# A two-layer encoder step: the last products, norm statistics, residual, normalising and final stores in halves of 512 columns, and an earlier start of the output projection

## The chip, the core and the metric

The kernel runs on one core of a Trainium2 chip. What counts is the device time of one execution in microseconds (us); the times below are medians of several executions. A profile is one execution taken apart instruction by instruction, with times counted from the start of its span.

## What is computed

Two layers work on 256 prompt tokens and 128 sample tokens (8 sequences of 16), each token a row of 1024 numbers. A layer has three parts; each is a norm, a large product and a gated residual, and every residual needs the whole row of a token before the next norm can begin:

```
def encoder_layer(x, c, ..., w_f1_in, w_f1_out, w_f2_in, w_f2_out, w_in, ..., w_out):
    mod = jax.nn.silu(c) @ w_ada + b_ada
    sh1, sc1, ga1, sh2, sc2, ga2, sh3, sc3, ga3 = [m[:, None, :] for m in jnp.split(mod, 9, axis=-1)]
    h = rms_norm(x, gains[0]) * (1 + sc1) + sh1
    x = x + MACARON_W * ga1 * rms_norm(swiglu(h, w_f1_in, w_f1_out), gains[1])
    h = rms_norm(x, gains[2]) * (1 + sc2) + sh2
    y, rows = token_mixing(h, ..., w_in, w_gate, b_gate, g_gla, w_out)
    x = x + ga2 * rms_norm(y, gains[3])
    h = rms_norm(x, gains[4]) * (1 + sc3) + sh3
    x = x + MACARON_W * ga3 * rms_norm(swiglu(h, w_f2_in, w_f2_out), gains[5])
    return x, rows
```

`token_mixing` holds three kinds of attention (stick-breaking, gated linear, top-k sparse); their outputs are put side by side and multiplied by `w_out`. All inputs and outputs are float32.

## The kernel before

**Engines and order.** The order of every engine's instructions is written out by hand, in one block per engine, and semaphores (`x_normed`, `y_done`, ...) tie the blocks together. An engine works strictly in its own order: what stands behind a waiting instruction waits too. TensorE (PE) multiplies; ScalarE (ACT) squares, takes roots and makes the high parts of the operands; VectorE (DVE) gates, adds, normalises and makes the low parts; SyncE (SP) starts the weight loads and the final stores; GpSimd (POOL) starts the loads of the modulation weights `w_ada` and some stores.

**Products.** A float32 product is made from a high and a low part of each operand: three matmuls, high by high, high by low, low by high. Weights come in units of 2048 columns per partition in two buffers; ACT makes `w_hi`, DVE makes `w_lo`. The first unit of the next product goes to buffers of its own, `first_hi` (ACT, `split_first_hi`) and `first_lo` (DVE, `split_first_lo`). PE reports every unit it has used in `unit_used`.

**The boundary.** The rest of this text calls a boundary the stretch from the last products of one part to the first matmul of the next one. There are six: `nth` 0 (after the first feed-forward part), 1 (after the output projection `w_out`) and 2 (after the second feed-forward part) in layer 0 and in layer 1. The last of the six has no product behind it, only the stores. In the last two weight units (`last_two`) PE goes tile by tile, in the order `TILES = (2, 0, 1)`: first the 128 sample tokens, then the two halves of the prompt. The row of a tile, 1024 columns of `y`, lies in two PSUM banks of 512 columns (`y_half`). For each tile, after `y_done`:
- DVE multiplies the right half by the gate (`gate_y`, L1265), and ACT waits for that before it squares the right half (L895); the left half goes the other way round: ACT squares it first (L892), DVE gates it after (L1268). Two sums of squares lie in `stat`.
- ACT takes the root (L899), DVE inverts it (L1270) and makes the new residual `x` in one instruction of 1024 columns (L1272).
- ACT squares the new `x` (L829) and takes the root (L831); DVE inverts it (L1176) and normalises the row (L1178).
- PE transposes the eight chunks of the normed row (L1725, L1731). ACT scales and shifts the prompt columns (`modulate`, L886 and L887), DVE those of the samples: scale (L1210), shift (L1216), high part (L1249), low part (L1251), 1024 columns each, and then the low parts of the prompt columns, one chunk of 128 features at a time (L1257).
PE meanwhile does what is left for the third tile, and quarters of the modulation product (L1755).

**The output projection.** Ahead of boundary 1, ACT and DVE make the operands of `w_out` from the three attentions. PE takes its first unit tile by tile (0, 1, 2) and waits ahead of tile 0 for three signals `mix_lo` (the low parts of the stick-breaking outputs; the third is `mix_low_samples`, L1424). DVE inverts four standard deviations of the gated attention (`invert_gla_std`, L1635), two of them ahead of `mix_low_samples`. Before boundary 1 DVE also copies the gates of the samples from PSUM (`read_gate(1, 1)`, L1301), then makes the low part of the last unit of `w_out` (L1233).

## Time and profile before

| | us |
|---|---|
| median of 3 executions | 1661.43 (1660.7 to 1661.66) |
| the profiled execution | 1660.62 |
| its span, first to last instruction | 1659.0 |
| PE busy | 1593.5 |
| DVE busy | 813.0 |
| ACT busy | 580.0 |

The profiled execution is 0.8 us below the median; its span is 1.6 us shorter than its time. PE is busy for 96% of the span, so all that can be won on the other engines lies in the 65.5 us in which PE stands still and in the stretches in which its clock is low. The mean granted clock of PE over the span was 0.987 of full speed; full is 2.4 GHz, and the only other level in the rows is half of it, 1.2 GHz.

### The profile page before, as it was taken

What the parts mean: (1) busy time and instruction counts of PE and PEld (TensorE: products, weight loads), DVE (VectorE), ACT (ScalarE), POOL (GpSimd) and SP (SyncE); (2) the same over time, 40 slices, a digit from 0 to 9 for tenths busy, and PEclk for the clock granted to TensorE, in tenths of its full rate; (3) what the DMA queues carried; (4) which work ended last, traced back from release to release, by engine and by line L of the source; (5) the groups of instructions that cost most, each with busy time, mean ns of one, the idle gap of its engine ahead of it and who ended that gap; (6) DMA issues with size and microseconds to landing.
All of it is one profiled execution on the core that took longest, in us unless ns stands there. A gap on an engine that the chain in (4) does not pass through costs nothing.

```text
span 1659.0 us, 25807 instructions
## 1 busy us (share of the span) xinstructions
PE 1593.5 (96%) x10150; PEld 1450.5 (87%) x10150; DVE 813.0 (49%) x1147; ACT 580.0 (35%) x781; POOL 151.5 (9%) x227
## 2 busy tenths in 40 slices
PE   4999999989998899999999999999999988999998
PEld 2999998879987799998879999987999868999986
DVE  3433442358667634443364444335675775444424
ACT  3322222363454522222262222224535534222222
POOL 5000000010332000000010000000105210000000
PEclk7999999999999999999999999999999999999999
DMA  9577744653345477444557744355533263444432
GB/s 349 179 239 233 232 127 152 222 146 103 102 132 180 125 228 228 127 126 147 185 177 228 229 127 126 127 180 176 153 114 112 72 229 85 124 127 124 136 125 77
DMA packets 252694, 266.01 MB, mean 160 GB/s; under 512 B 11679, under 2 KB 216605, under 8 KB 252610
## 3 DMA queue, kind: packets, MB, share of 16 engines
q1 hardware_dynamic: 230512, 183.52, 36.8%
q0 software_dynamic: 22080, 81.26, 14.2%
q8 instruction: 61, 1.00, 0.2%
q14 instruction: 23, 0.19, 0.0%
q10 hardware_dynamic: 18, 0.04, 0.0%
HBM read 258.70 MB, written 6.09 MB: 160 GB/s over the span
## 4 chain that ended last, share of the span: by engine, by line
PE 86%; DVE 6%; ACT 3%; DMA 2%; DVEq 1%; SPq 1%; issue 1%; ACTq 0%
PE ps L1792 19%; PE ps L1794 19%; PE ps L1793 19%; PE ps L1837 7%; PE ps L1839 7%; PE ps L1841 7%; PE ps L1755 2%; DVE x L1272 1%; DMA w_raw<-in_w_ffn_in_dram 1%; DMA w_ada_g<-in_w_ada_dram 1%; ACT square_out L829 1%; SPq L508 1%; DMA w_raw<-in_w_in_dram 0%; PE ps L1854 0%; DVE gate_tok L1178 0%
## 5 line engine op out<-in xcount | busy, mean ns | idle before, releaser
L1792 PE MATMUL ps<-act_hi,w_hi 128*128 128x384 f32 x1696 | 572.7, 338 | 0.0
L1794 PE MATMUL ps<-act_hi,w_lo 128*128 128x384 f32 x1696 | 567.3, 334 | 0.0
L1793 PE MATMUL ps<-act_lo,w_hi 128*128 128x384 f32 x1696 | 566.9, 334 | 0.0
L1233 DVE TENSOR_TENSOR w_lo<-w_raw,w_hi 128x2048 fp32r<-128x2048 f32 x158 | 363.7, 2302 | 234.9 <-ACT w_hi L874 206.5
L1792 PEld LDWEIGHTS ps<-act_hi,w_hi 128*128 128x128 f32 x1696 | 318.4, 188 | 10.3 <-issue 9.9
L874 ACT ACTIVATE w_hi<-w_raw 128x2048 fp32r<-128x2048 f32 x128 | 245.3, 1917 | 227.5 <-PE ps L1841 226.8
L1793 PEld LDWEIGHTS ps<-act_lo,w_hi 128*128 128x128 f32 x1696 | 318.6, 188 | 0.0
L1794 PEld LDWEIGHTS ps<-act_hi,w_lo 128*128 128x128 f32 x1696 | 318.4, 188 | 0.0
L927 ACT ACTIVATE silu_g<-ps 128x384 f32<-128x384 f32 x88 | 43.3, 492 | 552.2 <-PE ps L1794 552.2
L1309 DVE TENSOR_TENSOR hid_f<-silu_g,ps 128x384 f32<-128x384 f32 x88 | 48.8, 554 | 381.8 <-ACT silu_g L927 381.8
L1837 PE MATMUL ps<-w_hi,hid_hi 128*128 128x512 f32 x528 | 164.2, 392 | 0.0
L1839 PE MATMUL ps<-w_hi,hid_lo 128*128 128x512 f32 x528 | 163.2, 390 | 0.0
L1841 PE MATMUL ps<-w_lo,hid_hi 128*128 128x512 f32 x528 | 162.7, 389 | 0.0
L1839 PEld LDWEIGHTS ps<-w_hi,hid_lo 128*128 128x128 f32 x528 | 99.4, 188 | 20.9
L1841 PEld LDWEIGHTS ps<-w_lo,hid_hi 128*128 128x128 f32 x528 | 99.3, 188 | 20.9
L1837 PEld LDWEIGHTS ps<-w_hi,hid_hi 128*128 128x128 f32 x528 | 98.5, 188 | 19.4
L861 ACT ACTIVATE w_hi<-w_raw 128x2048 fp32r<-128x2048 f32 x30 | 57.5, 1918 | 1.9 <-PE ps L1841 1.9
L681 POOL DMA_DIRECT2D w_ada_g<-in_w_ada_dram x16 | 11.4, 714 | 486.6 <-PE ps L1841 476.5
L1315 DVE TENSOR_TENSOR hid_lo<-hid_f,hid_hi 128x384 f32 (+1 forms) x88 | 49.1, 558 | 10.9
L691 POOL DMA_DIRECT2D w_ada_sb<-in_w_ada_dram x32 | 23.1, 723 | 282.3 <-PE ps L1755 280.1
L1792 PE MATMUL ps<-act_hi,first_hi 128*128 128x384 f32 x96 | 34.7, 361 | 12.6 <-DVE act_lo L1257 12.6
L1755 PE MATMUL ps<-w_ada_sb,silu_cT 128*32 128x256 f32 x752 | 45.7, 382 | 0.0
(386 smaller groups left out, 1437.3 us busy)
## 6 DMA issues: line engine op xcount, KB each, us to landing
w_raw<-in_w_ffn_in_dram SPq DMA_DIRECT2D x176, 512.0 KB, 5.1
w_ada_sb<-in_w_ada_dram POOLq DMA_DIRECT2D x45, 1024.0 KB, 7.1
w_raw<-in_w_ffn_out_dram SPq DMA_DIRECT2D x88, 512.0 KB, 4.1
w_raw<-in_w_in_dram SPq DMA_DIRECT2D x46, 512.0 KB, 4.7
w_ada_g<-in_w_ada_dram POOLq DMA_DIRECT2D x16, 1024.0 KB, 5.5
w_raw<-in_w_out_dram SPq DMA_DIRECT2D x16, 512.0 KB, 5.9
w_ada_g<-in_w_ada_dram SPq DMA_DIRECT2D x5, 1024.0 KB, 11.8
w_ada_s<-in_w_ada_dram POOLq DMA_DIRECT2D x3, 1024.0 KB, 9.7
```

Source lines behind the costliest of these rows:

```text
L861: act.activation(w_hi[slot][:], w_raw[slot][:], ACT.Copy).then_inc(hi_ready.sem, 1)
L874: act.activation(w_hi[slot][:], w_raw[slot][:], ACT.Copy).then_inc(hi_ready.sem, 1)
L1233: dve.tensor_tensor(w_lo[slot][:], w_raw[slot][:], w_hi[slot][:].bitcast(F32), ALU.subtract).then_inc(lo_ready.sem, 1)
L1309: dve.tensor_tensor(hid_f32[:], silu_g[:, s % 2, :], ps[:, IN_BANK[s % 2] + 1, 0:N], ALU.mult)
L1315: dve.tensor_tensor(hid_lo[:, chunk, :], one, hid_hi[:, chunk, :].bitcast(F32), ALU.subtract).then_inc(hidden_ready.sem, 1)
L1755: m = pe.matmul(ps[32 * g:32 * g + 32, bank, 0:256], silu_cT[:, 2 * q + k, :], w_ada_slot[slot][:, k, 256 * g:256 * g + 256], start=(q + k ...
L1792: pe.matmul(out, w, a, start=first, stop=False)
L1793: pe.matmul(out, w, al, start=False, stop=False)
L1794: return pe.matmul(out, wl, a, start=False, stop=last)
L1837: pe.matmul(y_half(tile, half), a, w_hi[slot][:, cols[half]], start=first, stop=False)
L1839: pe.matmul(y_half(tile, half), al, w_hi[slot][:, cols[half]], start=False, stop=False)
L1841: m = pe.matmul(y_half(tile, half), a, w_lo[slot][:, cols[half]], start=False, stop=last)
```

## The change

- **Last products.** In the last unit, `last_products` makes the left 512 columns of a tile first (six matmuls into one bank, then `y_left_done`), and then the right ones (six into the other bank).
- **Statistics.** ACT squares the left half after `y_left_done` and the right half after `y_done`; DVE gates each half after ACT has squared it. The sum of squares of the new `x` is taken in two halves too, and the sum of the left half and the epsilon is made by DVE (`X_LEFT_MEAN`).
- **Residual and normalising.** Both are two instructions of 512 columns, each with a signal of its own; PE transposes the left four chunks after `x_left_normed`.
- **Samples.** At boundary 1 of both layers, and at the start of layer 0, DVE makes the samples' scale, shift, high and low parts in halves (`split_all_by_halves`), with the chunks of the prompt between the steps of the right half. At boundary 1 the transposed right half goes to bank 7 instead of 5, because the next product writes bank 5. The boundaries 0 and 2 keep the steps of 1024 columns.
- **Output projection.** The banks of the stick-breaking outputs are moved, so that tile 0 waits for two signals `mix_lo` and tile 1 for the third; the second `invert_gla_std` comes after `mix_low_samples`, inside the loop over the heads; the low part of the last unit of `w_out` is made ahead of `read_gate(1, 1)`.
- **Waits split by pair of heads.** PE waits for `keep_ready` and `wt_ready` two heads at a time.
- **Stores.** Each of the three final stores is made in two halves.

The core of the diff:

```diff
                 def sum_y(nth, k):
-                    wait_y(act, l, nth, k)
+                    act.wait_ge(y_left_done.sem, y_left_done.at(l, TT * nth + k + 1))
                     act.activation(square_out[:, 0:512], y_half(TILES[k], 0), ACT.Square, scale=float(D) ** -0.5,
                                    accum_out=st(k, LEFT_SUM)).then_inc(y_left_squared.sem, 1)
-                    act.wait_ge(y_right_gated.sem, y_right_gated.at(l, TT * nth + k + 1))
+                    wait_y(act, l, nth, k)
...
                 def sum_new_x(nth, k):
+                    act.wait_ge(x_left_ready.sem, x_left_ready.at(l, TT * nth + k + 1))
+                    act.activation(square_out[:, 0:512], x[:, TILES[k], 0:512], ACT.Square, scale=float(D) ** -0.5,
+                                   accum_out=st(k, X_LEFT_SUM)).then_inc(x_left_squared.sem, 1)
                     act.wait_ge(x_ready.sem, x_ready.at(l, TT * nth + k + 1))
-                    sum_x(k)
+                    act.activation(square_out[:, 512:1024], x[:, TILES[k], 512:1024], ACT.Square, scale=float(D) ** -0.5,
+                                   accum_out=st(k, X_SUM))
+                    act.drain()
+                    act.wait_ge(x_left_mean.sem, x_left_mean.at(l, TT * nth + k + 1))
+                    act.activation(st(k, X_STD), st(k, X_SUM), ACT.Sqrt, bias=st(k, X_LEFT_MEAN)).then_inc(x_std.sem, 1)
...
                 def norm_new_x(nth, k):
+                    dve.wait_ge(x_left_squared.sem, x_left_squared.at(l, TT * nth + k + 1))
+                    dve.tensor_scalar(st(k, X_LEFT_MEAN), st(k, X_LEFT_SUM), EPS, None, ALU.add).then_inc(x_left_mean.sem, 1)
                     dve.wait_ge(x_std.sem, x_std.at(l, TT * nth + k + 1))
...
+                def split_all_by_halves(nth):
+                    shift_half(nth, 0)
+                    high_half(0)
+                    low_half(0)
+                    split_prompt(nth, 0)
+                    if nth == 2:
+                        scale_half(nth, 1)
+                    split_prompt(nth, 1)
+                    shift_half(nth, 1)
+                    split_prompt(nth, 2)
+                    high_half(1)
+                    split_prompt(nth, 3)
+                    low_half(1)
+                    for f in range(4, KD):
+                        split_prompt(nth, f)
...
                 mix_low_prompts(1)
                 invert_gla_std(0)
-                invert_gla_std(1)
                 mix_low_samples()
...
+                split_lo(U_WOUT + 3, (U_WOUT + 3) % 2)
                 read_gate(1, 1)
-                split_lo(U_WOUT + 3, (U_WOUT + 3) % 2)
...
+                    def last_products(k):
+                        tok, slot = slice(TILES[k] * P, (TILES[k] + 1) * P), (u + 1) % 2
+                        for half in range(2):
+                            out = y_half(TILES[k], half)
+                            for kc in range(2):
+                                a, al = src_hi[:, chunks[1] + kc, tok], src_lo[:, chunks[1] + kc, tok]
+                                cols = slice(kc * 1024 + half * 512, kc * 1024 + half * 512 + 512)
+                                pe.matmul(out, a, w_hi[slot][:, cols], start=False, stop=False)
+                                pe.matmul(out, a, w_lo[slot][:, cols], start=False, stop=False)
+                                m = pe.matmul(out, al, w_hi[slot][:, cols], start=False, stop=(kc == 1))
+                            if half == 0:
+                                m.then_inc(y_left_done.sem, 1)
+                        return m
...
-                pe.wait_ge(mix_lo.sem, mix_lo.at(l, 3))
+                pe.wait_ge(mix_lo.sem, mix_lo.at(l, 2))
                 for tile in (0, 1, 2):
+                    if tile == 1:
+                        pe.wait_ge(mix_lo.sem, mix_lo.at(l, 3))
```

DVE at a boundary, first tile (`gate_tok` holds the gate and then the gated row), before:

```order
L1265 TENSOR_TENSOR gate_tok<-ps,gate_tok 128x512 [waits y_done]
L1267 TENSOR_SCALAR stat<-stat 128x1 [waits y_left_squared]
L1268 TENSOR_TENSOR gate_tok<-ps,gate_tok 128x512
L1270 RECIPROCAL stat<-stat 128x1 [waits y_std]
L1272 SCALAR_TENSOR_TENSOR x<-gate_tok,stat,x 128x1024
L1176 RECIPROCAL stat<-stat 128x1 [waits x_std]
L1178 TENSOR_SCALAR gate_tok<-x,stat 128x1024
```

The same place after:

```order
L1326 TENSOR_SCALAR stat<-stat 128x1 [waits y_left_squared]
L1327 TENSOR_TENSOR gate_tok<-ps,gate_tok 128x512
L1329 TENSOR_TENSOR gate_tok<-ps,gate_tok 128x512 [waits y_right_squared]
L1331 RECIPROCAL stat<-stat 128x1 [waits y_std]
L1334 SCALAR_TENSOR_TENSOR x<-gate_tok,stat,x 128x512 x2
L1340 TENSOR_SCALAR stat<-stat 128x1 [waits x_left_squared]
L1342 RECIPROCAL stat<-stat 128x1 [waits x_std]
L1346 TENSOR_SCALAR gate_tok<-x,stat 128x512 x2
```

The gate of the right half has moved behind ACT's square of it, and a small addition (L1340) stands between the residual and the root that ACT takes of the new row.

DVE at the output projection (`rstd`, `sumsq`, `scaled` and `last_std` hold the four standard deviations; `act_lo<-ps,act_hi 64x2x128` is `mix_low_samples`), before:

```order
L1635 RECIPROCAL rstd<-rstd 128x384 [waits gla_std]
L1635 RECIPROCAL sumsq<-sumsq 128x384 [waits gla_std]
L1424 TENSOR_TENSOR act_lo<-ps,act_hi 64x2x128 [waits mix_hi]
...
L1233 TENSOR_TENSOR w_lo_56<-w_raw_52,w_hi_54 128x2048 [waits hi_ready]
L1669 TENSOR_TENSOR gla_out<-gla_out,rstd 128x384 [waits gla_gated]
L1669 TENSOR_TENSOR gla_out<-gla_out,sumsq 128x384 [waits gla_gated]
L1640 TENSOR_TENSOR act_lo<-gla_out,act_hi 128x384 [waits gla_hi]
L1635 RECIPROCAL scaled<-scaled 128x384 [waits gla_std]
L1233 TENSOR_TENSOR w_lo_57<-w_raw_53,w_hi_55 128x2048 [waits hi_ready]
```

The same place after:

```order
L1706 RECIPROCAL rstd<-rstd 128x384 [waits gla_std]
L1495 TENSOR_TENSOR act_lo<-ps,act_hi 64x2x128 [waits mix_hi]
...
L1247 TENSOR_TENSOR w_lo_56<-w_raw_52,w_hi_54 128x2048 [waits hi_ready]
L1739 TENSOR_TENSOR gla_out<-gla_out,rstd 128x384 [waits gla_gated]
L1706 RECIPROCAL sumsq<-sumsq 128x384 [waits gla_std]
L1739 TENSOR_TENSOR gla_out<-gla_out,sumsq 128x384 [waits gla_gated]
L1711 TENSOR_TENSOR act_lo<-gla_out,act_hi 128x384 [waits gla_hi]
L1706 RECIPROCAL scaled<-scaled 128x384 [waits gla_std]
L1247 TENSOR_TENSOR w_lo_57<-w_raw_53,w_hi_55 128x2048 [waits hi_ready]
```

The second reciprocal has moved from ahead of `mix_low_samples` to a place between two weight splits.

PE at a boundary, the first tile's transposes and the last products behind them, before and after:

```order
L1841 MATMUL ps<-w_lo_57,hid_hi 128x512 x2
L1725 MATMUL ps<-ident,gate_tok 128x128 [waits x_normed]
L1725 MATMUL ps<-ident,gate_tok 128x128 x7
L1837 MATMUL ps<-w_hi_55,hid_hi 128x512 x2
L1839 MATMUL ps<-w_hi_55,hid_lo 128x512 x2
L1841 MATMUL ps<-w_lo_57,hid_hi 128x512 x2
```

```order
L1942 MATMUL ps<-w_hi_55,hid_lo 128x512
L1794 MATMUL ps<-ident,gate_tok 128x128 [waits x_left_normed,gate_read]
L1794 MATMUL ps<-ident,gate_tok 128x128 x3
L1794 MATMUL ps<-ident,gate_tok 128x128 [waits x_normed]
L1794 MATMUL ps<-ident,gate_tok 128x128 x3
L1940 MATMUL ps<-w_hi_55,hid_hi 128x512
L1941 MATMUL ps<-w_lo_57,hid_hi 128x512
L1942 MATMUL ps<-w_hi_55,hid_lo 128x512
```

The products of two banks in turn have become runs into one bank, and the eight transposes wait in two groups of four.

## Rows read from the trace of the kernel before

**Rows 1.** The page: the chain that ended last, shares of the span by engine.

```profile
PE 86%; DVE 6%; ACT 3%; DMA 2%; DVEq 1%; SPq 1%; issue 1%; ACTq 0%
```

**Rows 2.** PE's waits, whole span: engine, line, releaser: total us, times, longest us.

```profile
PE ps L1792 <- DVE act_lo L1257: 12.6, 6, 4.2
...
PE ps L1725 <- DVE gate_tok L1178: 9.5, 6, 2.7
PE ps L1837 <- DVE w_lo L1233: 7.6, 2, 3.8
...
PE ps L1731 <- DVE spare_tok L1178: 3.7, 5, 0.7
PE ps L1837 <- DVE act_lo L1424: 3.1, 2, 1.6
```

**Rows 3.** The chain in time, boundary 2 of layer 0: start us, us, what.

```profile
841.28 0.70 DVE gate_tok L1265
842.01 0.60 ACT square_out L895
842.75 1.28 ACT L899
844.62 1.30 DVE x L1272
845.94 1.06 ACT square_out L829
847.72 0.76 DVE gate_tok L1178
...
852.42 0.70 DVE gate_tok L1265
...
854.46 1.30 DVE x L1272
...
857.57 0.75 DVE gate_tok L1178
...
859.52 1.23 DVE gate_tok L1216
...
861.59 1.23 DVE act_lo L1251
```

**Rows 4.** Timeline of PE: start us, us, engine line op out<-in xcount [idle before <- releaser].

```profile
848.53 0.33 PE L1725 MATMUL ps<-ident,gate_tok 128*128 128x128 f32 x1 [1.85 <-DVE gate_tok L1178]
```

**Rows 5.** Windows: stretch us, busy (x) of PE PEld DVE ACT POOL, clock, DMA, GB/s.

```profile
40.40:44.20 3.80, 3.80 (x12) 3.80 (x13) 2.29 (x7) 3.80 (x9) 0.00 (x0) 0.50 0.87 348
537.40:542.60 5.20, 5.20 (x12) 4.09 (x13) 2.29 (x1) 1.69 (x1) 0.00 (x0) 0.50 0.74 203
563.60:566.30 2.70, 2.67 (x8) 2.70 (x9) 2.08 (x6) 2.70 (x7) 0.00 (x0) 0.50 0.03 9
1147.30:1150.80 3.50, 3.50 (x14) 3.03 (x13) 2.08 (x4) 0.98 (x3) 0.00 (x0) 0.57 0.02 5
1375.40:1378.90 3.50, 3.49 (x11) 3.50 (x12) 2.48 (x7) 3.50 (x8) 0.00 (x0) 0.52 0.00 0
62.00:70.00 8.00, 8.00 (x47) 8.00 (x47) 2.45 (x2) 0.30 (x1) 1.17 (x2) 1.00 0.86 303
780.00:820.00 40.00, 40.00 (x178) 33.14 (x177) 11.31 (x5) 9.59 (x5) 1.43 (x2) 1.00 0.56 184
```

**Rows 6.** Timeline of ACT and DVE, boundary 1: start us, us, instruction, [idle before <- releaser].

```profile
537.18 1.91 ACT L867 ACTIVATE first_hi<-w_raw 128x2048 fp32r<-128x2048 f32 x1 [7.89 <-DMA w_raw<-in_w_ffn_in_dram]
...
539.12 2.29 DVE L1238 TENSOR_TENSOR first_lo<-w_raw,first_hi 128x2048 fp32r<-128x2048 f32 x1 [1.88 <-ACT first_hi L867]
542.88 0.69 DVE L1265 TENSOR_TENSOR gate_tok<-ps,gate_tok 128x512 f32<-128x512 f32 x1 [1.46 <-PE ps L1841]
...
1352.45 2.29 DVE L1238 TENSOR_TENSOR first_lo<-w_raw,first_hi 128x2048 fp32r<-128x2048 f32 x1 [2.39 <-ACT first_hi L867]
```

**Rows 7.** Timeline at the end: start us, us, instruction, [idle before <- releaser].

```profile
1654.72 1.28 DVE L1272 SCALAR_TENSOR_TENSOR x<-gate_tok,stat,x 128x1024 f32<-128x1024 f32 x1
```

More of the change, by code:

```diff
@@ L587, in _ @@
             for k, tile in enumerate(TILES):
-                sp.wait_ge(x_ready.sem, x_ready.at(LAST, 2 * TT + k + 1))
                 dst = T["y_prompt"][0, tile * P:(tile + 1) * P, :] if tile < 2 else T["y_sample"].rearrange("b s d -> (b s) d")
-                sp.dma_start(dst, x[:, tile, :]).then_inc(y_stored, 16)
-            sp.wait_ge(y_stored, 16 * TT)
+                for ready, cols in ((x_left_ready, slice(0, 512)), (x_ready, slice(512, 1024))):
+                    sp.wait_ge(ready.sem, ready.at(LAST, 2 * TT + k + 1))
+                    sp.dma_start(dst[:, cols], x[:, tile, cols]).then_inc(y_stored, 16)
+            sp.wait_ge(y_stored, 2 * 16 * TT)
         @block.gpsimd
@@ L1263, in gate_y @@
                     gate = gate_tok[:, tile // 2, :]
-                    wait_y(dve, l, nth, k)
-                    dve.tensor_tensor(own_tok[tile][:, 512:1024], y_half(tile, 1), gate[:, 512:1024], ALU.mult).then_inc(y_right_gated.sem, 1)
                     dve.wait_ge(y_left_squared.sem, y_left_squared.at(l, TT * nth + k + 1))
@@ L1268, in gate_y @@
                     dve.tensor_tensor(own_tok[tile][:, 0:512], y_half(tile, 0), gate[:, 0:512], ALU.mult)
+                    dve.wait_ge(y_right_squared.sem, y_right_squared.at(l, TT * nth + k + 1))
+                    dve.tensor_tensor(own_tok[tile][:, 512:1024], y_half(tile, 1), gate[:, 512:1024], ALU.mult)
                     dve.wait_ge(y_std.sem, y_std.at(l, TT * nth + k + 1))
@@ L1720, in _, with transpose_samples @@
             pe.matmul(ps[:, 7, 384:408], head, ident[0:24, 0:24], start=True, stop=True).then_inc(head_tr.sem, 1)
-            def transpose_samples():
-                for f in range(KD):
-                    m = pe.transpose(ps[:, 4 + f // 4, (f % 4) * P:(f % 4 + 1) * P], own_tok[2][:, f * P:(f + 1) * P], ident[:])
-                m.then_inc(sample_tr.sem, 1)
+            def transpose_samples(banks=SAMPLE_BANKS, chunks=range(KD)):
+                for f in chunks:
+                    m = pe.transpose(ps[:, banks[f // 4], (f % 4) * P:(f % 4 + 1) * P], own_tok[2][:, f * P:(f + 1) * P], ident[:])
+                return m
             def transpose_prompts(t, chunks):
@@ L1860, in products @@
                         for kc in range(2):
-                            m = tile_products((u + n) % 2, TILES[k], src_hi, src_lo, chunks[n] + kc, kc, False, n == 1 and kc == 1)
+                            m = tile_products((u + n) % 2, TILES[k], src_hi, src_lo, chunks[n] + kc, kc, False, False)
+                        return m
+                    def last_products(k):
[10 more added lines that the diff above has]
+                                m.then_inc(y_left_done.sem, 1)
                         return m
```

109 lines of the change are left out of this document (74 added, 35 removed).

## The prediction

> **What bounds the kernel now.** The chain of waits comes first, by engine [rows 1]: PE has 86% of it, DVE and ACT together 9%. PE is busy for 1593.5 of 1659.0 us, and the change takes no matmul away, so it can win only where PE stands still or where its clock is low. PE's own waits [rows 2] say where it stands still because of this code: 12.6 us ahead of the first matmul of a product (6 times, the longest 4.2 at the start), 9.5 ahead of the first tile's transposes (6 times, at most 2.7; 1.85 at the boundary shown here [rows 4]), 3.7 ahead of the second tile's, 7.6 for the low part of the last `w_out` unit (2 times 3.8), 3.1 for `mix_low_samples` (2 times 1.6). That is 36.5 us. The chain in time through one boundary [rows 3] shows the first tile go from 841.28 to the transposes at 848.53 [rows 4] and the last tile from 852.42 past 862.8, ACT and DVE taking turns and each waiting for the other's whole row. Last, the windows [rows 5] show where PE worked at 1.2 GHz: half the length of such a stretch is lost, so 1.9 us at the start, 2.6 from 537.4 (after a wait of 3.8), 1.3 from 563.6, 1.7 from 1147.3 and 1.7 from 1375.4 (after another 3.8).
>
> **First tile, each boundary.** Before, ACT's right square starts 0.73 after the left one (841.28 to 842.01 [rows 3]). Now the left half is done six matmuls early, 6 x 0.225 = 1.35 us (178 matmuls in 40 us [rows 5]), so the left square is over when the right half is ready: -0.73. From the residual's start to the end of the square of the new row it is 844.62 to 847.0; with halves of about 0.65, DVE and ACT overlap by one half: -0.4. The first four transposes wait for half a normed row, -0.35, but the last four for the whole. Products behind them start 1.2 us earlier. PE was idle for 1.85 there, so PE itself is no bound. At boundary 0 of layer 0 the idle time is 2.7, since `first_lo` held DVE's gate back and with it ACT's right square; ACT no longer waits for that gate: 2.0 there.
>
> **Last tile, each boundary.** Its gate starts at 852.42 and the residual at 854.46, 2.04 later. New: the right square waits only for PE (0.7), the right gate waits behind it (0.65) and the reciprocal behind that (0.25): 1.65, so -0.4. Here the change adds a wait. ACT's root of the second tile's new row needs the left sum that DVE adds (L1340), and DVE comes to it only behind the third tile's residual. ACT's squares of the third tile are queued behind that root, and PE's last transposes wait for them. By the rows' durations ACT comes free some 0.8 later relative to the residual than now. Net: the last normed row is complete 0.4 later relative to `y_done` than before. So a boundary keeps 1.2 - 0.4 = **0.8 us** (boundary 2 of layer 0), **1.6** at boundary 0 of layer 0. At boundary 0 of layer 1 the transposes and last products run in the low stretch from 1147.3, which came after a wait like the one shown [rows 4]; with that wait down to about 0.6 I take the clock to stay at 2.4 GHz: 0.8 + 1.6 = **2.4**.
>
> **Samples in halves.** The four DVE steps after the normed row take 858.3 (857.57 + 0.75) to 862.8 [rows 3]: 4.5 us. In halves the first matmul needs half of each, 0.7 + 0.7 + 0.45 + 0.65: 2.5, and behind both stands the same prompt chunk. That is -2.0 at boundary 1. The right half's steps lie between the chunks; DVE then makes a chunk in about 1.1 us and PE uses one in 6 x 0.17 = 1.0 (47 matmuls in 8 us [rows 5]), so I give back 0.3 in all. At the start of layer 0 the scale is already made; shift, high and low halve: -1.4. PE is in the low clock there, and a start 1.4 earlier may or may not bring the rise of the clock forward: **1.4**, ends 0.7 and 3.3.
>
> **Output projection and boundary 1.** PE starts tile 0 1.5 us earlier (it no longer waits for `mix_low_samples`). The low part of the last unit is ready about 3.6 earlier: DVE no longer waits for the second gate transposes. So PE ends its products early. But the next part's `first_hi` waits for a weight load until 537.18 and DVE is in `first_lo` until 541.4, in layer 1 until 1354.7 [rows 6]; the DMA engines are full there, and the load's bytes and those ahead of it are unchanged. I take the landing as unchanged; the reciprocal now stands ahead of the split that frees the buffer, which may make it 1.6 later, and the earlier stores may make it 0.8 earlier. Layer 0: DVE was idle for 1.46 before the first gate (541.4 to 542.88) and the clock was low; now it gates at once: residual -1.9, transposes -2.6. Layer 1: DVE was busy, so only -0.4 and -0.7: -1.1. PE now stands idle for some 4.0 and 4.6 us ahead of these transposes. After both waits of 3.8 the rows show a low clock, so I charge the last products 1.7 us each. Then the last tile (+0.4), the samples (-2.0), and the low stretch at the start of the next product, which cost 1.3 and 1.7 after waits of 3.8; that wait is now 2.4, longer than one that brought the clock down (1.85) and shorter than one that did not (2.7), so half: -0.7 and -0.9. Layer 0: 2.6 - 1.7 - 0.4 + 2.0 + 0.7 = **3.2**. Layer 1: 1.1 - 1.7 - 0.4 + 2.0 + 0.9 = **1.9**.
>
> **The end.** Last residual at 1654.72 for 1.28 us [rows 7]; the same steps give it 0.75 earlier. The span ends at 1659.0, 3.0 behind it; the last store now holds half the bytes. No row has a store of that size; it saves between nothing and half the 3.0, and I take 0.25: **1.0** in all. The Trainium skill (DMA: Bandwidth & Descriptors, "Anatomy of one DMA") puts a fixed part of about 2.0 us ahead of a part that goes with the bytes, which would save 0.6 here and make the sum 0.35 larger.
>
> **Costing nothing:** the moved banks, the split waits for pairs of heads (DVE's scans hold PE there), the two extra starts of stores (SP is idle).
>
> Sum: 1.4 + 1.6 + 3.2 + 0.8 + 2.4 + 1.9 + 1.0 - 0.3 = **12.0 us**. The profiled execution took 1660.6, the median is 0.8 above; the difference goes to the median: 1661.4 - 12.0 = **1649.4 us**.
>
> **Rivals.**
> *The clock stays up at boundary 1.* If the idle 4.0 and 4.6 do not lower it (or the load lands earlier), 3.4 and the other half of the next stretch, 1.6, come back: 17.0, 1644.4. Against: both waits of 3.8 lowered it. For: one wait of 2.7 did not.
> *Halves cost more than they give.* A 512-column gate takes 0.70, a 1024-column shift 1.23 [rows 3], so a cut costs 0.17 where both halves are on the path. If two or three cuts and the new wait of ACT each lie on the path, 0.8 more per boundary at five boundaries: gain 8.0, 1653.4. This is also what a rule gives: the Trainium skill (VectorE: DVE Perf Modes, "The TRN2 errata") has a fixed cost paid by every instruction anew, against which it wants operands of at least 512 elements. The rows agree in size, 0.17; but most second halves here run beside ACT or PE.
> *Runs into one bank stall PE: slower.* 36 matmuls per boundary, 216 in all, now accumulate six times running into one bank instead of two in turn. If each then took what it takes in the low clock (0.43 us, 12 in 5.2, instead of 0.225 [rows 5]), that is 216 x 0.21 = 45 us, net 33 slower: 1694. It decides from 12.0 / 216 = 0.055 us per matmul on. Against it: the first products of every part run all their matmuls into one bank, 0.170 us for 384 columns, per column no dearer than 0.225 for 512 in turn [rows 5].
> *The late load, or a step that is hidden.* If the load at boundary 1 comes 1.6 later in both layers, 3.2 less: 1652.6. If in addition the shortened waits only move into later ones, less than 3.3 is left.
>
> **How the numbers follow.** The forecast (9 to 15 us) 0.60; clock stays up 0.14; halves dearer or late load 0.19; nearly nothing left 0.04; slower 0.03. From the terms' ends, the range of 8 in 10 is a gain of 7 to 18.5: 1643 to 1654.5. Measurements of this kernel tell 0.2%, 3.3 us, from no change: faster 0.93, same 0.04, slower 0.03.
>
> **What would show it.** PE's waits: ahead of the first tile's transposes down to about 0.7 at boundaries 0 and 2, but up to 4 at boundary 1; ahead of the first matmul at boundary 1 from 3.8 to about 2.4; for the last `w_out` low part from 3.8 to 1.4. Windows: a low clock behind the transposes of boundary 1, none at boundary 0 of layer 1. `first_hi` still released by the load at boundary 1. Six matmuls into one bank in 1.36 us. I am wrong if the load lands at another time, or if the last tile's chain loses more than 0.4.

## The result, and the profile after

| | before | after |
|---|---|---|
| median, 14 executions each | 1661.55 us (1659.96 to 1664.52) | 1657.63 us (1655.57 to 1659.31) |
| the profiled execution | 1660.62 | 1656.61 |
| its span | 1659.0 | 1655.0 |
| PE busy | 1593.5 | 1602.8 |
| mean granted clock | 0.987 | 0.989 |

The ratio is 0.9976 (95% interval 0.9968 to 0.9985): 3.9 us faster, where 12.0 (1661.4 to 1649.4) were forecast, and outside the range of 1643 to 1654.5. The first number to look at is PE's busy time: it rose by 9.3 us, though no matmul was added and the mean clock is slightly higher. Here are the rows that answer to [rows 2] and [rows 1], PE's waits over the whole span and the page's chain by engine:

```profile
PE ps L1861 <- DVE act_lo L1270: 9.5, 6, 2.9
PE ps L1794 <- DVE gate_tok L1346: 8.9, 5, 4.0
...
PE ps L1800 <- DVE spare_tok L1346: 3.2, 5, 0.7
...
PE ps L1794 <- DVE gate_tok L1192: 2.2, 1, 2.2
...
PE ps L1940 <- DVE w_lo L1247: 1.4, 1, 1.4
```

```profile
PE 86%; DVE 7%; ACT 2%; DMA 2%; issue 1%; DVEq 1%; SPq 1%; ACTq 0%
```

The wait ahead of a product fell from 12.6 to 9.5, that for the last low part of `w_out` from 7.6 to 1.4, that for `mix_low_samples` (3.1) is gone from PE's longest waits; ahead of the first tile's transposes it is 8.9 + 2.2 against 9.5. These sum to 36.5 before and 25.2 after: the waits did shrink, by 11.3. The boundary of [rows 3] and [rows 4], boundary 2 of layer 0, in the chain in time (start us, us, what):

```profile
838.10 0.60 ACT square_out L902
...
838.86 1.28 ACT L906
...
840.73 0.76 DVE x L1334
841.51 0.72 ACT square_out L911 x2
842.24 0.57 ACT square_out L914
...
843.54 0.50 DVE gate_tok L1346
844.04 0.14 issue
844.17 1.06 PE ps L1794 x8
...
851.04 0.08 DVE stat L1340
851.14 0.30 ACT stat L918
```

The transposes come 0.50 us after the last product's end instead of 1.85. The addition at L1340 stands in the chain ahead of ACT's root, as the forecast had it. So where does the time go? The start of the first matmul of each product, from PE's timeline of the three kernels, tells it (the third column is the changed kernel with nothing but the addresses of the buffers restored, run 5 below):

| first matmul of | before | after | after, same addresses |
|---|---|---|---|
| layer 0, first part | 40.37 | 38.80 | 38.87 |
| token mixing | 350.34 | 349.34 | 346.92 |
| second feed-forward part | 563.63 | 559.43 | 556.12 |
| layer 1, first part | 863.30 | 859.17 | 853.55 |
| token mixing | 1163.13 | 1158.73 | 1150.75 |
| second feed-forward part | 1375.41 | 1370.34 | 1361.21 |
| end of the span | 1659.0 | 1655.0 | 1644.6 |

From 563.63 to 863.30 the kernel before takes 299.67, the changed one 299.74, though its boundary at the end of that stretch is shorter. The windows view, the same 40 us in the middle of that part's output product, has it. Before stands in [rows 5]: 178 matmuls. After (columns as in [rows 5]):

```profile
780.00:820.00 40.00, 40.00 (x173) 32.19 (x172) 13.28 (x7) 8.02 (x5) 0.71 (x1) 1.00 0.53 181
```

PE never waits there, its clock is full in both, and it does five matmuls fewer. The groups of instructions of these 40 us by form, before and after (line, engine, operation, tiles, shape, count | busy us, mean ns of one | idle us before):

```profile
L1841 PE MATMUL ps<-w_lo,hid_hi 128*128 128x512 f32 x60 | 18.5, 389 | 0.0
```

```profile
L1906 PE MATMUL ps<-w_hi,hid_hi 128*128 128x512 f32 x58 | 18.3, 396 | 0.0
```

The matmuls of 512 columns with `hid_hi` or `hid_lo` stationary became 7 ns longer on the mean, whichever of the three kinds they are. PE's timeline shows it too: the two rows below start six matmuls apart, 1.36 us before and 1.40 after.

```profile
780.35 0.62 PE L1837 MATMUL ps<-w_hi,hid_hi 128*128 128x512 f32 x2
...
781.71 0.62 PE L1837 MATMUL ps<-w_hi,hid_hi 128*128 128x512 f32 x2
```

```profile
779.64 0.63 PE L1906 MATMUL ps<-w_hi,hid_hi 128*128 128x512 f32 x2
...
781.04 0.63 PE L1906 MATMUL ps<-w_hi,hid_hi 128*128 128x512 f32 x2
```

Their mean distance from start to start over the whole trace (gaps of 260 ns and more left out) is 227.0 ns before and 233.3 after; with `act_hi` or `act_lo` stationary it is 227.9 and 227.5. There are 1584 of the first kind: 6.3 ns x 1584 = **10.0 us**. The instructions are the same. What moved is the data: `stat` has ten columns for each tile instead of eight, 120 bytes instead of 96, placed as 128, and all buffers placed behind it, `hid_hi` and `hid_lo` among them, lie 32 bytes further on, while `w_hi` and `w_lo`, ahead of it, stay. In the kernel before, each stationary operand of these matmuls stands a multiple of 512 bytes from its moving one (the starts of the buffers `w_hi` and `hid_hi` are 74240 bytes apart, and chunks and columns are cut in multiples of 512 bytes).

### The profile page after: what moved, and what is told of

Same layout as the page of the kernel before. It is cut to its first block, busy times and chain, and to the rows that moved or that the text cites. A ratio compares the mean times of both kernels' runs of the same rounds, so it can differ in the third digit from the quotient of the medians.

```text
span 1655.0 us, 25907 instructions
## 1 busy us (share of the span) xinstructions
PE 1602.8 (97%) x10150; PEld 1449.9 (88%) x10150; DVE 818.2 (49%) x1206; ACT 580.5 (35%) x811; POOL 151.6 (9%) x227
## 4 chain that ended last, share of the span: by engine, by line
PE 86%; DVE 7%; ACT 2%; DMA 2%; issue 1%; DVEq 1%; SPq 1%; ACTq 0%
PE ps L1861 19%; PE ps L1862 19%; PE ps L1863 19%; PE ps L1906 7%; PE ps L1910 7%; PE ps L1908 7%; PE ps L1824 2%; DMA w_ada_g<-in_w_ada_dram 1%; DVE x L1334 1%; DMA w_raw<-in_w_ffn_in_dram 1%; SPq L514 1%; PE ps L2196 1%; PE ps L1940 1%; PE ps L1942 1%; PE ps L1941 1%
## 5 line engine op out<-in xcount | busy, mean ns | idle before, releaser
L1906 PE MATMUL ps<-w_hi,hid_hi 128*128 128x512 f32 x480 | 151.8, 397 | 0.0
L1908 PE MATMUL ps<-w_hi,hid_lo 128*128 128x512 f32 x480 | 151.1, 395 | 0.0
L1910 PE MATMUL ps<-w_lo,hid_hi 128*128 128x512 f32 x480 | 151.1, 395 | 0.0
L1908 PEld LDWEIGHTS ps<-w_hi,hid_lo 128*128 128x128 f32 x480 | 90.2, 188 | 21.8
L1910 PEld LDWEIGHTS ps<-w_lo,hid_hi 128*128 128x128 f32 x480 | 90.2, 188 | 21.8
L1906 PEld LDWEIGHTS ps<-w_hi,hid_hi 128*128 128x128 f32 x480 | 89.5, 188 | 20.7
## 6 DMA issues: line engine op xcount, KB each, us to landing
w_ada_g<-in_w_ada_dram SPq DMA_DIRECT2D x5, 1024.0 KB, 11.9
```

The source lines that it names most:

```text
L1906: pe.matmul(y_half(tile, half), a, w_hi[slot][:, cols[half]], start=first, stop=False)
L1908: pe.matmul(y_half(tile, half), al, w_hi[slot][:, cols[half]], start=False, stop=False)
L1910: m = pe.matmul(y_half(tile, half), a, w_lo[slot][:, cols[half]], start=False, stop=last)
```

## Experiments on the addresses

Each run has the kernel before beside it on the same chip. The ns are the mean start-to-start distance of 512-column matmuls, taken as above. The ratio is an estimate from all executions of both kernels and need not be the quotient of the two medians.

**Run 1: the grid restored.**

```diff
         stat = place("stat", [P, 10 * TT])
+        stat_pad = place("stat_pad", [P, 8])
```

> The changed kernel with 32 bytes of padding behind `stat`, nothing else. Theory (address): the two new columns for each tile let `stat` grow from 96 to 120 bytes, 128 as placed, and so every buffer placed after it, the hidden activations `hid_hi` and `hid_lo` among them, starts 32 bytes off the 64-byte grid it stood on. In the trace of the changed kernel one matmul of `proj_out` of 512 columns takes 233.5 ns from start to start instead of 226.7, 1584 of them. With the padding the grid is restored (64 bytes beyond the place before): 227 ns again, PE's steady stretch of each feed-forward output 2 us shorter, four of them, 8 to 9 us in all: about 1649 us. Rival (code): the slower matmuls come from the changed instruction stream, not from addresses: 233.5 ns stay, and 1657.6 us.

Measured: 1657.59 us, ratio 0.9976 (0.9964 to 0.9988), 233.3 ns. The theory of a 64-byte grid falls: displaced by 64 bytes is as slow as by 32. On this run alone the rival (code) looked right.

**Run 2: the kernel before, displaced.**

```diff
         stat = place("stat", [P, 8 * TT])
+        stat_pad = place("stat_pad", [P, 8])
```

> The kernel before with 32 bytes of padding behind `stat` and no other edit. Address theory: 233.5 ns for a matmul of 512 columns with `hid_hi` or `hid_lo` stationary, 227 with `act_hi` or `act_lo`; 1661.5 + 8 to 10.5 = 1670 to 1672 us. Rival (code): 227 ns and 1661.5 us, no change.

Measured: 1672.18 us (5 executions) beside 1660.65, ratio 1.0052 (1.0029 to 1.0074), 233.3 ns. One unused buffer of 32 bytes makes the kernel before slower; the changed code is not needed for it. The windows row of the same 40 us:

```profile
780.00:820.00 40.00, 40.00 (x173) 32.22 (x172) 11.46 (x5) 9.57 (x5) 1.43 (x2) 1.00 0.48 159
```

**Run 3: everything displaced together.**

```diff
-        base = (nc.sbuf_base + 63) // 64 * 64
+        base = (nc.sbuf_base + 63) // 64 * 64 + 32
```

> The kernel before with every buffer 32 bytes further on, so that no distance between two buffers changes, but all stand off the grid of 64 bytes. If the position of the stationary operand itself counts: 233.5 ns for 512 columns in `proj_out`, and now in `w_out` too, 1670 us or more; the 384-column matmuls of the first products show whether their stationary weights, off the grid for the first time, cost too (up to 7 ns x 5088 = 35 us). If only the distance between the stationary and the moving operand counts: everything as before, 1661.5 us.

Measured: 1661.58 us, ratio 1.0000 (0.9984 to 1.0015), 227.0 ns.

```profile
780.00:820.00 40.00, 40.00 (x178) 33.10 (x177) 10.87 (x5) 9.59 (x5) 1.43 (x2) 1.00 0.54 184
```

So it isn't where an operand stands, but how far the buffers behind `stat` stand from those ahead of it. Ahead of it stand not only the moving operands `w_hi` and `w_lo`, but also `w_raw`, which the DMA engines fill, and all that ACT and DVE read and write while they split the weights. The traces rule those out as the cause: matmuls with `hid` stationary around which, for 0.3 us on either side, no instruction of ACT, DVE or POOL and no DMA packet runs start every 227.0 ns before (76 of them), but every 232.9 in the changed kernel (47) and 233.2 in run 2 (58). So no access of another engine or of a DMA is needed for a slow matmul; of the buffers ahead of `stat`, PE's own moving operands are left.

**Run 4: `hid_lo` alone.**

```diff
+        put = overlay(KF * N * 4 + 32)
         hid_lo = put("hid_lo", [P, KF, N], F32R)
...
-        put = overlay(KF * N * 4 * 2 + 3 * D * 4)
+        put = overlay(KF * N * 4 * 2 + 3 * D * 4 + 32)
         square_out = put("square_out", [P, D])
```

> The kernel before with `hid_lo` alone (and the token buffers behind it, which PE reads only in transposes) 32 bytes further on; `hid_hi` stays. Address theory: only the third of the matmuls that holds `hid_lo` stationary is slower, 6.8 ns x 528 = 3.6 us, some 2.8 of them outside the waits: 1664 to 1665 us. If any displacement slows all of them: 1670.

Measured: 1668.54 us, ratio 1.0036 (1.0022 to 1.0051), 231.8 ns over all three kinds: 4.8 x 1584 = 7.6 us, twice what was expected. The matmuls on `hid_hi`, which did not move, are slower too. In the trace the load of a matmul's stationary operand runs beside the matmul ahead of it, so a displaced `hid_lo` can also touch a neighbour. The same distances, sorted by what follows what, bear that out only in part: the longest, 234.7 ns, lies between the last matmul on `hid_hi` and the first on `hid_lo`, but between two matmuls that both hold `hid_hi` it is 230.7 and 231.2 as well, where it was 226.9 and 226.7 before. So the distance between the two operands of one matmul is not the whole rule; how a displaced buffer slows matmuls that don't use it stays open.

**Run 5: the changed kernel with the addresses of before.** The two new statistics share the slots of two that are no longer needed.

```diff
-        stat = place("stat", [P, 10 * TT])
+        stat = place("stat", [P, 8 * TT])
...
-            return stat[:, 10 * k + n:10 * k + n + 1]
+            return stat[:, 8 * k + n:8 * k + n + 1]
...
-        LEFT_SUM, RIGHT_SUM, LEFT_MEAN, Y_STD, Y_RSTD, X_SUM, X_STD, X_RSTD, X_LEFT_SUM, X_LEFT_MEAN = range(10)
+        LEFT_SUM, RIGHT_SUM, LEFT_MEAN, Y_STD, Y_RSTD, X_SUM, X_STD, X_RSTD = range(8)
+        X_LEFT_SUM, X_LEFT_MEAN = LEFT_SUM, LEFT_MEAN
```

> The changed kernel, with the two new statistics put into the slots of `LEFT_SUM` and `LEFT_MEAN` of the same tile, which are no longer needed by then, so `stat` keeps its 96 bytes and every buffer has the address of the kernel before. The first four runs left the theory: it is the distance between the stationary operand (`hid_hi`, `hid_lo`) and the moving one (`w_hi`, `w_lo`) that counts, since moving all buffers together by 32 cost nothing, moving those behind `stat` by 32 or by 64 cost 7 ns for each matmul, and moving `hid_lo` alone some. Expected: 227 ns for a matmul of 512 columns in `proj_out`, and 1657.6 - 8 to 10 = 1648 to 1650 us. Rival (something else in the changed instruction stream also slows them): 1657 us and 233 ns.

Measured: **1645.74 us** (4 executions) beside 1661.67, ratio 0.9908 (0.9893 to 0.9924), 227.0 ns. The ns are as expected, the time is 2.3 us below the expected 1648 to 1650. The span is 10.4 us shorter than the changed kernel's (1655.0 to 1644.6). The four stretches with an output product on `hid` give 2.3 to 2.4 us each, 9.5 together, for 10.0 worked out above; the other 0.9 is boundary 1 of layer 0, where this run's clock stayed high and the changed kernel's did not. It beats both kernels, and every instruction of the change is in it.

**Runs 6 and 9: how fine the grid is.** The kernel before with 256 and with 128 bytes behind `stat`.

```diff
         stat = place("stat", [P, 8 * TT])
+        stat_pad = place("stat_pad", [P, 64])
```

> The kernel before with 256 bytes of padding behind `stat`. In the kernel before, the distance from `w_hi` to `hid_hi` is 74240 bytes, a multiple of 512. If a distance that is a multiple of 256 is enough: 227 ns and 1661 us. If it must be a multiple of 512, or the exact place counts: 233 ns or more and about 1671 us.

> The kernel before with 128 bytes of padding behind `stat`. 32 and 64 bytes cost 7 ns for a matmul of 512 columns in `proj_out`, 256 cost nothing. If the distance has to be a multiple of 256 (or of more than 128): 233 ns and some 1671 us. If 128 is the grid: 227 ns and 1661 us.

Measured: with 256 bytes 1660.10 us, ratio 0.9992 (0.9982 to 1.0002), 227.0 ns; with 128 bytes 1667.01 us (3 executions), ratio 1.0040 (1.0025 to 1.0055), 232.4 ns. In all the cases so far the distance of before and one 256 bytes larger are fast, those 32, 64 and 128 larger are slow.

**Run 10: the other pair of operands.**

```diff
+        place("gap", [P, 8])
         w_raw = [place(f"w_raw{i}", [P, 2048]) for i in range(2)]
```

> The kernel before with 32 bytes of padding between `act_lo` and `w_raw`: `act_hi`, `act_lo` and `x` stay, all behind them moves together, so the distance from `w_hi`, `w_lo` to `hid_hi`, `hid_lo` is unchanged and that to `act_hi`, `act_lo` is 32 bytes larger. Expected by the distance theory: 227 ns in `proj_out`; in `w_out` (stationary `act`, moving `w`, 288 matmuls) 233 ns, 1 us a layer. For the 5088 matmuls of 384 columns (stationary `w`, moving `act`) two forecasts: 7 ns each, 35 us, so 1697 us, if the rule holds for them; 1663 us if it doesn't, for which speaks that `first_hi`, 32 bytes off in the changed kernel, kept its 173 ns.

Measured: 1660.22 us, ratio 0.9995 (0.9984 to 1.0006): 226.9 ns with `hid`, 233.3 with `act` stationary, and a median of 173 ns for the 384-column matmuls, as before. The groups from 515 to 530 us, before and in this run (the same stretch of `w_out`):

```profile
L1841 PE MATMUL ps<-w_lo,act_hi 128*128 128x512 f32 x22 | 6.8, 389 | 0.0
```

```profile
L1842 PE MATMUL ps<-w_lo,act_hi 128*128 128x512 f32 x20 | 6.3, 395 | 0.0
```

The slow matmuls went where the distance was spoiled. The 384-column products, whose operands are now 32 bytes off as well, don't pay; why not stays open. Their 5088 matmuls at 7 ns would have cost 35 us.

**Run 12: the ten columns kept, 256 bytes in all.**

```diff
         stat = place("stat", [P, 10 * TT])
+        stat_pad = place("stat_pad", [P, 56])
```

> The changed kernel as it is, ten columns for each tile in `stat`, with 224 bytes of padding behind it: the buffers behind it lie 256 bytes beyond their place before. If the distance is the whole cause: 227 ns in `proj_out` and 1646 us, as with `stat` at 96 bytes. If the ten columns themselves cost something: 1650 us or more.

Measured: 1649.88 us (4 executions), ratio 0.9930 (0.9915 to 0.9946), 227.0 ns. The matmuls are fast again, but the time lies between the two forecasts: each of its four executions (1647.52 to 1650.86) is longer than each of run 5's (1645.08 to 1646.89). The traces put the 3.1 us between the spans (1647.7 and 1644.6) in one place. From the 60th matmul behind the first one of token mixing to the same point of the second feed-forward part of layer 0 run 12 takes 212.89 us and run 5 209.54; every other such stretch agrees within 0.15. That place is boundary 1, and there run 12's PE worked at 1.2 GHz twice, behind the transposes and behind the first matmul, and run 5's did not. Run 12, then run 5:

```profile
544.10:547.50 3.40, 3.40 (x10) 2.63 (x9) 2.08 (x6) 0.69 (x2) 0.00 (x0) 0.50 0.00 0
557.70:561.10 3.40, 3.36 (x11) 3.39 (x12) 3.17 (x7) 3.40 (x8) 0.00 (x0) 0.51 0.43 176
```

```profile
544.10:547.50 3.40, 3.40 (x28) 2.37 (x31) 2.68 (x6) 1.30 (x4) 0.00 (x0) 1.00 0.00 0
557.70:561.10 3.40, 3.40 (x21) 3.30 (x20) 3.22 (x8) 3.40 (x8) 0.00 (x0) 1.00 0.02 10
```

So in the profiles the clock takes the whole difference, and the ten columns cost nothing elsewhere. Why the clock fell in the one and not in the other, and whether it did so in the executions without a profile, is not shown.

## Experiments on the terms of the sum

**Run 8: samples whole again.**

```diff
-                if l == 0:
-                    split_all_by_halves(0)
-                else:
-                    modulate_samples(0)
-                    split_samples()
-                    split_prompts(0)
+                modulate_samples(0)
+                split_samples()
+                split_prompts(0)
...
-                scale_half(2, 0)
-                split_all_by_halves(2)
+                modulate_samples(2)
+                split_samples()
+                split_prompts(2)
...
-                    banks = SAMPLE_BANKS_F2 if nth == 1 else SAMPLE_BANKS
+                    banks = SAMPLE_BANKS
```

> As the changed kernel with `stat` at 96 bytes, but the samples' scale, shift, high and low parts are made in steps of 1024 columns again, at the start and at boundary 1 of both layers. By the prediction's terms: 1.4 at the start, 2.0 plus the low clock behind it (0.7 and 0.9) at the two boundaries, less 0.3: 6.7 us slower than with halves. Rival: the halves only move the wait to the next chunks: under 2 us.

Measured: 1653.73 us, ratio 0.9960 (0.9945 to 0.9975); its span is 6.6 us longer than run 5's, its median 8.0. PE's wait ahead of the six products, in this run and in run 5:

```profile
PE ps L1860 <- DVE act_lo L1271: 14.6, 6, 4.2
```

```profile
PE ps L1862 <- DVE act_lo L1271: 9.5, 6, 2.9
```

The waits lengthened at all three places: 4.20 against 2.87 us at the start, 4.23 against 2.36 at each boundary 1, 5.1 us together, and the rest is clock. So the halves do win, and the total is the forecast one (6.7). Its parts are not: of the 6.6 us of span, boundary 1 of layer 0 has 4.9 (forecast 2.7), that of layer 1 has 1.4 (forecast 2.9), and all ahead of token mixing in layer 0 has 0.2 (forecast 1.4), as this profile got to its longer wait sooner.

**Run 11: two moves at the output projection undone.**

```diff
                 invert_gla_std(0)
+                invert_gla_std(1)
                 mix_low_samples()
...
-                    if h >= 1:
+                    if h >= 2:
                         invert_gla_std(h)
...
-                split_lo(U_WOUT + 3, (U_WOUT + 3) % 2)
                 read_gate(1, 1)
+                split_lo(U_WOUT + 3, (U_WOUT + 3) % 2)
```

> As the changed kernel with `stat` at 96 bytes, but with DVE's two moves at the output projection undone: the second reciprocal stands ahead of `mix_low_samples` again, and `read_gate(1, 1)` ahead of the last `split_lo` of `w_out`. By the prediction's reading the part ahead of boundary 1 wins only idle time, since the weight load sets the first gate there: PE's wait for the last low part is 3.8 us again instead of 1.4, the wait ahead of the transposes shorter by as much, the low clock comes earlier. Expected 0 to 2 us slower than 1645.7. Rival (the early end of the products is what won the 5.4 us found at boundary 1 of layer 0): 4 us or more slower.

Measured: 1646.48 us, ratio 0.9912 (0.9899 to 0.9926), against 0.9908: no difference. The wait for the last low part is back,

```profile
PE ps L1942 <- DVE w_lo L1248: 7.6, 2, 3.8
```

and that ahead of the first tile's transposes falls from 8.8 (5 times) to 2.6 (4 times). In layer 0 the trace shows why: ACT's `first_hi` waits for the weight load, and it starts 187.15 us after the first matmul of token mixing (347.85), in run 5 187.03.

```profile
535.00 1.91 ACT L875 ACTIVATE first_hi<-w_raw 128x2048 fp32r<-128x2048 f32 x1 [7.86 <-DMA w_raw<-in_w_ffn_in_dram]
```

As forecast, these two moves mostly exchange one wait for another. In layer 1 the stretch over the boundary is even 2.1 us shorter without them in this one profile (211.18 us against 213.33 in run 5, both from the 60th matmul behind the first of token mixing to that of the next part): the wait of 3.96 us ahead of the transposes is down to 0.64. In layer 0 it is 1.1 longer, and the times show no difference.

**Run 7: the left sum earlier.** The forecast's new wait, ACT's root behind the third tile's residual, taken away.

```diff
                     for ready, cols in ((x_left_ready, slice(0, 512)), (x_ready, slice(512, 1024))):
...
+                        if ready is x_left_ready and k == 2 and not (nth == 2 and l == LAST):
+                            add_left_sum(nth, 1)
...
                 def norm_new_x(nth, k):
 
-                    dve.wait_ge(x_left_squared.sem, x_left_squared.at(l, TT * nth + k + 1))
-                    dve.tensor_scalar(st(k, X_LEFT_MEAN), st(k, X_LEFT_SUM), EPS, None, ALU.add).then_inc(x_left_mean.sem, 1)
+                    if k != 1:
+                        add_left_sum(nth, k)
```

> As the changed kernel with `stat` at 96 bytes, and DVE adds the left sum of the second tile's new row between the two halves of the third tile's residual instead of behind both. Theory of the prediction (ACT's root waits for that addition, and the last tile's squares stand behind the root): ACT's wait of 0.78 us ahead of the root goes, the last normed row is complete 0.5 us earlier at each of five boundaries: 2 to 3 us less than the kernel with `stat` at 96 bytes alone, about 1646.5. Rival: the addition holds the third tile's residual and gives back what it wins: no difference.

Measured: 1647.07 us, ratio 0.9916 (0.9902 to 0.9929); its span, 1644.6, is that of run 5. The wait of PE for the second tile's rows fell,

```profile
PE ps L1808 <- DVE spare_tok L1354: 0.9, 5, 0.2
```

from 3.2 in run 5. From the 60th matmul behind the first one of a part to the same point of the next part, run 7 does show the forecast 0.5 us at four of the five boundaries (0.46, 0.51, 0.49 and 0.56 us less than in run 5). Boundary 1 of layer 0 takes 3.4 us more than in run 5 and gives all of it back, together with a lead of 1.4 us that run 7 had in the first product. Here are the windows at 1.2 GHz behind boundary 1 of layer 0, in run 7 and then the same two stretches of work in run 5 (the last two columns but one: clock, DMA share):

```profile
542.90:546.70 3.80, 3.80 (x10) 2.95 (x9) 1.61 (x4) 0.69 (x2) 0.00 (x0) 0.50 0.00 0
557.00:560.40 3.40, 3.40 (x12) 3.40 (x11) 3.25 (x9) 3.40 (x9) 0.00 (x0) 0.50 0.28 116
```

```profile
543.00:546.00 3.00, 2.96 (x17) 2.63 (x18) 2.92 (x7) 1.05 (x4) 0.00 (x0) 1.00 0.04 11
557.00:560.00 3.00, 3.00 (x19) 2.85 (x18) 2.85 (x8) 3.00 (x8) 0.00 (x0) 1.00 0.22 89
```

So the reading of ACT's root stands, but the expected 2 to 3 us don't appear in the time. That the clock took them is what one profile of each shows; whether it does so in every execution was not tried.

## Why the prediction was wrong, point by point

**The step that failed** is in no term of the sum. "What bounds the kernel now" said that the change "takes no matmul away, so it can win only where PE stands still or where its clock is low", and took for granted that PE's matmuls would cost what they cost before. "Costing nothing" listed the banks, the split waits and the stores, but not `stat`, whose two new columns are not even in the core of the diff that stands above. They moved `hid_hi` and `hid_lo` by 32 bytes against `w_hi` and `w_lo`, and 1584 matmuls then started every 233.3 ns instead of every 227.0. By the trace of the changed kernel that is 10.0 us; restoring the addresses gave back 10.4 of span, 9.5 of them in the output products, and 11.9 of the median (1657.63 to 1645.74).

**The other terms**, read from before against run 5, which differs from the changed kernel only in the addresses. Each is how much the lead over the kernel before grew from one row of the table above to the next; what the low clock at the start of a product takes or gives behind its first matmul is put to the boundary ahead of it:

| term | forecast | run 5 |
|---|---|---|
| start of layer 0 | 1.4 | 1.5 |
| boundary 0, layer 0 | 1.6 | 1.9 |
| boundary 1, layer 0 | 3.2 | 4.1, and 1.3 of low clock behind it |
| boundary 2, layer 0 | 0.8 | 0.95 |
| boundary 0, layer 1 | 2.4 | 2.6 |
| boundary 1, layer 1 | 1.9 | 1.8, less 1.2 of low clock behind it |
| end | 1.0 | 1.4 |
| sum | 12.3 - 0.3 | 14.4 |

With their low clock the two boundaries 1 give 5.4 and 0.65 in this pair of profiles; the changed kernel's own profile gives 4.5 and 0.7. One pair of profiles says little here, as the clock falls in one execution and not in another. The stretch from the 60th matmul behind the first of token mixing to the same point of the second feed-forward part, in all profiles with the old boundary and undisturbed `w_out` (before and runs 2, 3, 4, 6, 9) and all with the whole change and no other (the changed kernel and runs 1, 5, 12), takes:

| stretch over boundary 1 | old, six profiles | changed, four profiles | difference | forecast |
|---|---|---|---|---|
| layer 0 | 214.8 (213.6 to 215.5) | 210.8 (209.5 to 212.9) | 4.0 | 3.2 |
| layer 1 | 215.1 (214.0 to 217.0) | 213.3 (213.2 to 213.4) | 1.8 | 1.9 |

The start scatters too: the first matmul comes at 38.7 to 40.7 us in the old ones (39.9 on the mean) and at 37.8 to 38.9 in the changed ones (38.6), so 1.3 for a forecast of 1.4. In the one pair both terms were mis-sized by the clock. In layer 0 the charge of 1.7 for the products behind a long wait was not due in run 5 (PE waited 2.84 and stayed at 2.4 GHz, after a low stretch from 506.7 to 510.5 that the changed kernel does not have), and the whole 1.3 of the next product came back, not half: 2.6 - 0.4 + 2.0 + 1.3 = 5.5. In the changed kernel the charge was due:

```profile
544.83 1.94 PE L1794 MATMUL ps<-ident,gate_tok 128*128 128x128 f32 x8 [3.40 <-DVE gate_tok L1346]
```

Eight transposes take 1.94 us there, and 1.06 in the chain at 844.17. In layer 1 the wait is 3.98 there and 3.96 in run 5. In the changed kernel PE then worked at the low clock for about 6 us (clock 0.55 over 6.6 us, so about 3.0 lost where 1.7 were charged):

```profile
1354.40:1361.00 6.60, 6.53 (x20) 5.25 (x20) 3.82 (x9) 1.30 (x5) 0.00 (x0) 0.55 0.05 12
```

In run 5 the low clock was shorter behind the transposes, but came again for the start of the next product, for 5.4 us instead of 3.5, a loss of 1.0 where 0.9 were to come back:

```profile
1361.70:1367.10 5.40, 5.40 (x18) 5.40 (x17) 4.25 (x10) 5.40 (x10) 0.00 (x0) 0.50 0.01 2
```

The wait ahead of both products was 2.36 in run 5, and one was followed by a low clock and the other wasn't. "So half" was the right price for not knowing, and it stays so: the length of the last wait alone doesn't decide. The kernel before shows it as well. Its wait of 1.85 us at boundary 2 of layer 0 [rows 4] was not followed by a low clock, the same wait at boundary 0 of layer 1 was [rows 5]:

```profile
848.50:852.00 3.50, 3.47 (x20) 3.01 (x20) 2.69 (x5) 0.98 (x3) 0.00 (x0) 1.00 0.02 5
```

```profile
1146.73 0.61 PE L1725 MATMUL ps<-ident,gate_tok 128*128 128x128 f32 x2 [1.85 <-DVE gate_tok L1178]
```

At that place the clock stayed at 1.00 in five of the six other profiles with the old boundary (runs 2, 4, 6, 9 and 10, waits of 1.69 to 1.85); run 3's fell after 1.85. So the 1.6 us that the prediction added at boundary 0 of layer 1 was there to be won in the profile it read, and 2.6 for 2.4 is in part luck: in five of these seven profiles there was no low clock to win back.

**What came as forecast.** Waits, in the changed kernel: 0.50 ahead of the first tile's transposes at boundary 2 (forecast 0.7), 3.40 and 3.98 at boundary 1 (4.0 and 4.6), 2.36 ahead of the first matmul there (2.4), 1.4 for the last low part (1.4, in layer 0 alone; in layer 1 it is gone). The clock stays up at boundary 0 of layer 1:

```profile
1143.70:1147.60 3.90, 3.88 (x24) 3.08 (x28) 3.67 (x9) 1.25 (x5) 0.00 (x0) 1.00 0.01 4
```

The new wait of ACT's root is there, 0.78 for a forecast of "some 0.8":

```profile
851.14 0.29 ACT L918 ACTIVATE stat<-stat 128x1 f32<-128x1 f32 x1 [0.78 <-DVE stat L1340]
```

**The end.** The last store, 256 KB, takes 2.03 us from issue to landing, the one of 512 KB took 2.60, and the span ends 2.4 behind the last residual instead of 3.0. The DMA view, before and after:

```profile
out_y_prompt_dram<-x SPq DMA_DIRECT2D x2, 512.0 KB, 2.6
```

```profile
out_y_prompt_dram<-x SPq DMA_DIRECT2D x4, 256.0 KB, 2.0
```

The sum had 0.25 for this, so the term was sized 0.3 too small. The Trainium skill (DMA: Bandwidth & Descriptors, "Anatomy of one DMA") gives about 2.0 us and a part that goes with the bytes, fitted for DMAs that GpSimd starts; these stores are started by SP. The trace agrees with the part that goes with the bytes (0.57 saved for an estimate of 0.6), not with the fixed one: the two stores leave about 1.5 us for it, an estimate.

**The rivals.** *Runs into one bank* are refuted by the changed kernel itself. In `w_out`, where the operands did not move, three of them in PE's timeline start 0.23 apart, as two banks in turn did:

```profile
533.56 0.39 PE L1942 MATMUL ps<-w_hi,act_lo 128*128 128x512 f32 x1
533.79 0.39 PE L1940 MATMUL ps<-w_hi,act_hi 128*128 128x512 f32 x1
534.02 0.39 PE L1941 MATMUL ps<-w_lo,act_hi 128*128 128x512 f32 x1
```

It had looked for a slower matmul, but in 216 places; the slower matmuls stood in 1584. *Halves cost more than they give*: two halves of the residual take 1.41 instead of 1.30, two of the normalising 0.88 instead of 0.75, and run 8 shows the samples' halves to win 6.6 us of span; with the addresses restored the whole gain is 14.4 us of span, where the rival had 8.0, so it is out. *The late load* is out too: `first_hi` starts 186.4 and 186.65 us after the first matmul of token mixing in the changed kernel, 186.8 and 187.4 before. (The profile of the changed kernel puts its wait down to "issue", so it does not itself show the load as the releaser; run 11 does.) *The clock stays up at boundary 1* came true for layer 0 in run 5, not in the changed kernel. Nearly nothing left, with a chance of 0.04, is close to what was measured, but not by its mechanism.

## What to carry to other kernels

A new column in a small buffer is a change to every buffer placed behind it. Before costing an edit at nothing, compare the addresses of the operands of the matmuls too, above all how far the stationary and the moving one stand apart; here a distance that was spoiled by 32 bytes took about two thirds of the gain. And read a term that hangs on the clock from several profiles: the low clock came and went between profiles with the same wait. When PE's busy time grows without a new matmul, take the count of matmuls in equal windows of undisturbed work before looking at the waits.

## What the runs showed of the hardware

**The distance between buffers.** Matmuls of 512 float32 columns with a stationary operand of 128 x 128 start every 227.0 ns when the buffers of the stationary operand (`hid_hi`, `hid_lo`) and of the moving one (`w_hi`, `w_lo`) stand as in the kernel before or 256 bytes further apart, every 233.3 ns at 32 or 64 bytes more, and every 232.4 at 128 more. Moving all buffers together by 32 bytes changes nothing. With `act` in place of `hid` the same 32 bytes cost 5.4 ns (227.9 to 233.3). Matmuls of 384 columns keep a median of 173 ns either way. With one of two stationary buffers moved (run 4) the matmuls on the other are slow as well. Which unit of the memory causes it, and what a distance between 128 and 256 would do, wasn't tried.

**The clock.** At boundary 0 of layer 1, with the old boundary, a wait of 1.85 us was followed by 1.2 GHz in two profiles (before and run 3) and by 2.4 GHz in two others (runs 6 and 10). After the two waits of 2.36 us in run 5 the clock was high once and low once.
